# Rotary angles moved to GpSimd, parameter loads to SyncE, a residual add split, and transposes moved into the convolution's projection

## The edit

- The rotary angles are computed by GpSimd in 15 operations (each low-order subtraction as a multiply and a subtract), each but the last two waited for by the next; VectorE no longer does them.
- All parameter loads are issued by SyncE, ahead of the four `lambda` loads; GpSimd issues none.
- At the start, the second group of unread products grows from 10 to 22.
- After each of the first block's output projections, the residual add of chunk 1 is made in two parts (128 and 384 columns); TensorE waits for the first part ahead of the first transpose and for the second ahead of the next one; the unread products there go from 3 to 1.
- In `cc_mid` the unread products go from 14 to 5, and transposes 4 to 7 of `xn` move into the first tile of the output projection, one behind each of its first four blocks.

```diff
@@ SyncE
             sp.dma_start(slab_view(raw, streams[0], 1, 1), streams[0].src(0, 1)).then_inc(raw_landed[1], 16)
+            load_params(sp, par_landed)
             for k, name in enumerate(("a_lambda_q1_2", "a_lambda_q2_2", "a_lambda_k1_2", "a_lambda_k2_2")):
                 sp.dma_start(lvec[:, k:k + 1], A[name].rearrange("a d -> d a")).then_inc(lam_landed, 16)
-            load_params(sp, 0, par_landed)
@@ VectorE
-            first_angles()
             first_low(hi_half, 1, 0)
-            first_rests()
...
+            def residual_first(post):
+
+                dve.wait_ge(out_gained, 4 * post + 2)
+                for at, end in ((0, P), (P, 512)):
+                    op = dve.scalar_tensor_tensor(out=h_chunk(1)[:, at:end], in0=gained[1][:, at:end], scalar=orstd[:, 1:2],
+                                                  in1=h_chunk(1)[:, at:end], op0=ALU.mult, op1=ALU.add)
+                    op.then_inc(h_ready if at else h_first, 1)
...
                     factor(1)
-                    residual(B["post"], 1)
+                    residual_first(B["post"])
                     residual(B["post"], 2)
@@ GpSimd
-            load_params(pool, 1, par_landed_pool)
+            def first_angles():
+
+                pool.wait_ge(pos_landed, 32)
+                then(pool.tensor_copy(trig[0][:], pos_i[:]))
+                then(pool.tensor_scalar(trig[1][:], trig[0][:], freq[:, 0:1], None, ALU.mult))
+                then(pool.tensor_scalar(trig[0][:], trig[1][:], 1.0 / TWO_PI, ROUND, ALU.mult, ALU.add))
+                then(pool.tensor_scalar(trig[0][:], trig[0][:], ROUND, None, ALU.subtract))
+                for part in (PI_A, PI_B, PI_C):
+                    then(pool.tensor_scalar(trig[3][:], trig[0][:], part, None, ALU.mult))
+                    then(pool.tensor_tensor(trig[1][:], trig[1][:], trig[3][:], ALU.subtract))
...
+            first_angles()
@@ TensorE
-            warm_up(10)
+            warm_up(22)
...
+            def turn_back(k):
+
+                for t in range(2):
+                    mm = pe.transpose(ps[:, (0, 2, 1, 3)[k % 4], t * P:(t + 1) * P], xn[:, t, k * P:(k + 1) * P], ident[:])
+                mm.then_inc(cc_back, 1)
...
                         if n:
-                            keep_on(3)
-                            pe.wait_ge(h_ready, h0 + 2)
+                            keep_on(1)
+                            pe.wait_ge(h_first, pre.base["post"])
                         for k in range(2):
+                            if n and k == 1:
+                                pe.wait_ge(h_ready, h0 + 2)
                             turn_tokens(k, 1).then_inc(turned, 1)
...
                                 mm = mm3(out_chunk(n), hid_hi[:, k0 + k, c], hid_lo[:, k0 + k, c], wh[:, k, :], wl[:, k, :],
                                          k0 + k == 0 and ph.bias is None, k0 + k == kf - 1)
+                                if ph.prior.kind == "cc_mid" and j == 0 and t == 0:
+                                    pe.wait_ge(cc_silu, k + 1)
+                                    turn_back(k + 4)
...
-                    for _ in range(14):
+                    for _ in range(5):
                         pe.matmul(ps[:, 4, :], identb[:], maskb[:, 0:512], start=True, stop=True)
...
-                    for k in range(KD):
-                        pe.wait_ge(cc_norm, 4 if k >= 4 else 2)
-                        if k >= 4:
-                            pe.wait_ge(cc_silu, k - 3)
-                        elif k >= 2:
-                            pe.wait_ge(cc_norm, 4)
-                        for t in range(2):
-                            mm = pe.transpose(ps[:, (0, 2, 1, 3)[k % 4], t * P:(t + 1) * P], xn[:, t, k * P:(k + 1) * P], ident[:])
-                        mm.then_inc(cc_back, 1)
+                    for k in range(4):
+                        pe.wait_ge(cc_norm, 4 if k >= 2 else 2)
+                        turn_back(k)
```

More of the change, by code:

```diff
@@ L441, in build @@
         hot_landed = sem("hot_landed")
+        h_first = sem("h_first")
         raw_first = sem("raw_first")
-        par_landed, par_landed_pool = sem("par_landed"), sem("par_landed_pool")
+        par_landed, angle = sem("par_landed"), sem("angle")
         pos_landed, lam_landed, rel_landed = sem("pos_landed"), sem("lam_landed"), sem("rel_landed")
@@ L988, in mix2_tensor, with load_params @@
             project(15)
-        def load_params(eng, share, landed):
-            row, n = 0, 0
+        def load_params(eng, landed):
+            row = 0
             for name, rows in param_rows():
@@ L1009, in load_params @@
                 for dst, piece in pieces:
-                    if n % 2 == share:
-                        eng.dma_start(dst, piece).then_inc(landed, 16)
-                    n += 1
+                    eng.dma_start(dst, piece).then_inc(landed, 16)
         block = ctx.enter_context(nc.Block())
@@ L1492, in _ @@
             dve.memset(mark[:, 26:27], 0.0).then_inc(silu_ready, 2)
[L1494 to L1512, removed]
             def first_tables():
@@ L2033, in _, with then @@
         def _(pool):
-            load_params(pool, 1, par_landed_pool)
+            turns = [0]
+            def then(ins):
+                turns[0] += 1
+                ins.then_inc(angle, 1)
+                pool.wait_ge(angle, turns[0])
+            def first_angles():
[7 more added lines that the diff above has]
+                    then(pool.tensor_tensor(trig[1][:], trig[1][:], trig[3][:], ALU.subtract))
+                edge = 3.1415925
+                then(pool.tensor_scalar(trig[3][:], trig[1][:], math.pi / 2, None, ALU.add))
+                then(pool.tensor_scalar(trig[0][:], trig[3][:], math.pi, -TWO_PI, ALU.is_gt, ALU.mult))
+                then(pool.tensor_tensor(trig[3][:], trig[3][:], trig[0][:], ALU.add))
+                pool.tensor_scalar(trig[2][:], trig[1][:], edge, -edge, ALU.min, ALU.max).then_inc(arg_ready, 1)
+                pool.tensor_scalar(trig[3][:], trig[3][:], edge, -edge, ALU.min, ALU.max).then_inc(arg_ready, 1)
+            first_angles()
             for ph in phases:
@@ L2118, in _ @@
             pe.transpose(ps[:, 0, 0:KD], gain0_stage[:], ident[0:KD, 0:KD]).then_inc(par_turned, 1)
-            warm_up(10)
+            warm_up(22)
             def turn_params():
-                pe.wait_ge(par_landed, 16 * (n_par_loads - n_par_loads // 2))
-                pe.wait_ge(par_landed_pool, 16 * (n_par_loads // 2))
+                pe.wait_ge(par_landed, 16 * n_par_loads)
                 for t in range(n_par_tiles):
```

## What the kernel has to compute

```python
def rms_norm(x, gain): ...
# rotary angles, from the positions, for layers 0 and 3
ang = positions.astype(jnp.float32)[..., None] * inv_freq
cos, sin = jnp.cos(ang)[:, :, None, :], jnp.sin(ang)[:, :, None, :]

def conformer_conv_mixer(x, w_pw1, b_pw1, w_dw, b_dw, ln_g, ln_b, w_pw2, b_pw2):
    a, g = jnp.split(x @ w_pw1 + b_pw1, 2, axis=-1)
    h = a * jax.nn.sigmoid(g)
    h = causal_dwconv(h, w_dw) + b_dw
    h = jax.nn.silu(layer_norm(h, ln_g, ln_b))
    return h @ w_pw2 + b_pw2

def first_block(x, ...):
    h = x
    for i in range(DEPTH):                       # DEPTH = 4
        a = rms_norm(h, mix_norm_pre[i])
        m = ...                                  # the layer's mixer of a
        h = h + rms_norm(m, mix_norm_post[i])
        f = conv_ffn(rms_norm(h, ffn_norm_pre[i]), ffn_w_in[i], ffn_w_conv[i], ffn_w_out[i])
        h = h + rms_norm(f, ffn_norm_post[i])
    return h
```

## The kernel as it stood

| what | value |
|---|---|
| median of 3 runs | 2230.7 us |
| profiled execution, its own time | 2230.04 us |
| its span in the trace | 2228.2 us |
| TensorE matmul busy | 2176.5 us (98%) |
| VectorE busy | 1507.0 us (68%) |
| ScalarE busy | 1011.1 us (45%) |
| GpSimd busy | 475.0 us (21%) |
| chain that ended last, TensorE's part | 90% |
| granted clock 10 to 14, 14 to 18, 18 to 22 us | 0.83, 0.50, 0.81 |
| granted clock 900 to 905, 905 to 910 us | 1.00, 0.69 |
| issue to landing of a 1 MB weight slab, first 40 us (median of 4) | 6.4 us |
| GpSimd, one 128x256 f32 multiply | 766 ns |

### Its profile

The page is one execution under the profiler, slowest core; times in us unless marked ns, Lnnn a source line. Parts: engine busy times, 40 slices in busy tenths (PEclk is TensorE's granted clock), DMA queues, the critical chain, the costliest instruction groups (busy, mean ns, idle before and its releaser), DMA issues.

```text
span 2228.2 us, 43510 instructions
## 1 busy us (share of the span) xinstructions
PE 2176.5 (98%) x16324; PEld 1999.6 (90%) x16324; DVE 1507.0 (68%) x2455; ACT 1011.1 (45%) x1364; POOL 475.0 (21%) x514
## 2 busy tenths in 40 slices
PE   7999999999999999999999999999999999989999
PEld 7998779989899888799899977899799999769999
DVE  7884878847688667688588748788465455645553
ACT  4334555544455442555443345555443343444442
POOL 3220005500145232055122200155023100101330
PEclk9999999999999999999999999999999999889999
DMA  5555135564555643255645550355545555104554
GB/s 182 185 183 188 58 118 172 188 212 157 194 170 184 202 155 121 69 179 182 208 160 184 189 189 20 129 183 189 198 151 169 177 163 179 39 1 151 184 184 141
DMA packets 299904, 350.28 MB, mean 157 GB/s; under 512 B 7588, under 2 KB 254950, under 8 KB 299814
## 3 DMA queue, kind: packets, MB, share of 16 engines
q1 hardware_dynamic: 298070, 347.05, 47.5%
q10 hardware_dynamic: 1360, 1.77, 0.2%
q0 software_dynamic: 384, 0.24, 0.0%
HBM read 346.35 MB, written 2.68 MB: 157 GB/s over the span
## 4 chain that ended last, share of the span: by engine, by line
PE 90%; DVE 4%; ACT 3%; DMA 2%; issue 1%; ACTq 0%; SPq 0%; DVEq 0%
PE ps L2136 25%; PE ps L2138 25%; PE ps L2137 25%; PE ps L2498 2%; PE ps L2469 1%; PE ps L2445 1%; PE ps L2456 1%; ACT w_hi L1138 1%; DVE w_lo L1557 1%; PE ps L2230 1%; PE ps L2225 1%; PE ps L2226 1%; PE ps L953 1%; DMA raw<-in_ffn_w_in_dram 1%; DMA raw<-in_sc_w_in_dram 1%
## 5 line engine op out<-in xcount | busy, mean ns | idle before, releaser
L1557 DVE TENSOR_TENSOR w_lo<-raw,w_hi 128x2048 fp32r<-128x2048 f32 (+4 forms) x311 | 697.6, 2243 | 463.2 <-ACT w_hi L1138 463.1
L2136 PE MATMUL ps<-a_hi,w_hi 128*128 128x256 f32 (+1 forms) x3176 | 898.1, 283 | 5.3 <-DVE w_lo L1557 4.8
L2138 PE MATMUL ps<-a_hi,w_lo 128*128 128x256 f32 (+1 forms) x3176 | 897.1, 282 | 0.0
L2137 PE MATMUL ps<-a_lo,w_hi 128*128 128x256 f32 (+1 forms) x3176 | 897.0, 282 | 0.0
L1138 ACT CAST w_hi<-raw 128x2048 fp32r<-128x2048 f32 (+3 forms) x319 | 589.9, 1849 | 562.6 <-PE ps L2138 528.2
L2136 PEld LDWEIGHTS ps<-a_hi,w_hi 128*128 128x128 f32 x3176 | 600.3, 189 | 7.9 <-DVE w_lo L1557 5.1
L2138 PEld LDWEIGHTS ps<-a_hi,w_lo 128*128 128x128 f32 x3176 | 600.9, 189 | 0.0
L2137 PEld LDWEIGHTS ps<-a_lo,w_hi 128*128 128x128 f32 x3176 | 597.7, 188 | 0.1
L2046 POOL TENSOR_TENSOR hs<-sg,cv 128x256 f32<-128x256 f32 x88 | 67.4, 766 | 676.9 <-DVE cv L1882 676.9
L2053 POOL CAST hid_hi<-hs 128x256 f32 (+3 forms) x132 | 135.8, 1029 | 324.2 <-DVE hs L1928 309.9
L2138 PE MATMUL ps<-w_hi,hid_lo 128*128 128x512 f32 x480 | 189.8, 395 | 0.0
(11 more groups left out here) (339 smaller groups left out, 2755.5 us busy)
## 6 DMA issues: line engine op xcount, KB each, us to landing
raw<-in_ffn_w_in_dram SPq DMA_DIRECT2D x88, 1024.0 KB, 5.1
raw<-in_attn_w_qkv_dram SPq DMA_DIRECT2D x71, 1024.0 KB, 5.0
raw<-in_ffn_w_out_dram SPq DMA_DIRECT2D x32, 1024.0 KB, 5.0
raw<-in_ffn_w_gate_dram SPq DMA_DIRECT2D x22, 1024.0 KB, 5.1
raw<-in_ffn_w_up_dram SPq DMA_DIRECT2D x22, 1024.0 KB, 5.1
raw<-in_ffn_w_down_dram SPq DMA_DIRECT2D x16, 896.0 KB, 4.7
raw<-in_sc_w_in_dram SPq DMA_DIRECT2D x12, 1024.0 KB, 5.4
raw<-in_ffn_w_out_dram SPq DMA_DIRECT2D x16, 768.0 KB, 4.3
```

Source lines behind the costliest of these rows:

```text
L1557: dve.tensor_tensor(o, src, hi.bitcast(F32), ALU.subtract).then_inc(lo_ready, 1)
L2136: pe.matmul(o, wh, xh, start=start, stop=False)
L2137: pe.matmul(o, wh, xl, start=False, stop=False)
L2138: return pe.matmul(o, wl, xh, start=False, stop=stop)
```

## Measured

About level: a run takes 0.30% less time than it did.

Over 8 runs each, the kernel after took 2221.48 us (2218.82 to 2224.34) and the kernel before 2228.84 us (2224.41 to 2233.0). The ratio is 0.9970 with a 95% interval of 0.9959 to 0.9982, so the gain is 6.7 us (4.0 to 9.1). The profiled execution has a span of 2221.9 us.

What follows compares the result with a forecast made beforehand. TensorE was taken to set the time, busy for 98% of the span and carrying 90% of the chain. Gains of 4.3 + 1.5 + 1.7 = 7.5 us gave 2223.2 us, range 2218.5 to 2227.5 us.

Steps and rivals of the forecast that it cites:

- the step for the start: Start of the kernel: the 2.36 us TensorE wait before the first `a_lo` goes, and 1.5 us of it survives as gain.
- 1.8 us for the earlier Silu: Conformer layer: nine products fewer take about 2.0 us off, so Silu should start about 1.8 us earlier.
- The term of 4.3 us: Conformer layer: gain from fewer unread products and a projection that begins once the first block has gone through Silu, 4.3 us.
- the clock, 0.69 at 905 to 910 us before: Conformer layer, first tile of the projection: ScalarE's pace stretches the tile, and the clock may be low again.
- the delayed slab load: Start: SyncE's next weight load moves from 18.03 to about 22.5 us, the slab arriving near 29, about when ScalarE cast it.
- 1.7 us forecast: Split residual add: first transpose released about half a microsecond sooner, 1.7 us counted over the eight places.
- the waits for residual adds: Transposes between the stages: such waits cost 5.6 us in 10 times before the change.
- The forecast's way to a slower kernel: Start starved some 5 us, clock behind eight residuals about 0.5 us each; about 2236 us if conformer gain fails; slower: 0.03.

## Looking back

### Why the prediction came out near, and which step failed

The forecast was 2223.2 us, 7.5 us less than the 2230.7 us known then, as the sum of 4.3 us in the conformer layer, 1.5 at the start and 1.7 from the split residual add. The kernel took 2221.5 us beside 2228.8 us of the kernel before: 7.4 us less by the medians, 6.7 (4.0 to 9.1) by the ratio. The sum came out close although the step for the start failed. By the traces the parts are 3.9 us in the conformer layer, about 2 us from the split residual add and a loss of about 1.2 us at the start, together 4.7 us, which the interval allows as well as 7.5. That the median came out at 7.4 is in part luck.

**The main cause is the conformer layer.** Alone, its part took the kernel from 2228.1 to 2223.4 us, a ratio of 0.9982 (0.9971 to 0.9992), which is 4.0 us (1.8 to 6.5). It is the largest part by the traces; the times alone don't set it apart from the split residual add (3.6 us, 0.7 to 6.5). Before, 14 unread products and the bias products held TensorE until 902.4 us, and all eight pairs of transposes had to pass before the projection started, at 906.31. Now Silu starts 7.1 us behind the start of the convolution's transposes (898.92 - 891.78) instead of 9.0 (902.68 - 893.67), and the projection starts 8.7 us behind it (900.52 - 891.78) instead of 12.6. The forecast of 1.8 us for the earlier Silu was right: fewer unread products alone brought the first projection product forward by 1.9 us, and the moved transposes alone by 2.1 us. Both together brought it forward by 3.9 us, where 906.31 to about 902.5, 3.8 us, was forecast. The term of 4.3 us measured 3.9 us against the profiled execution of before.

**What the clock adds there differs between executions.** The forecast said the clock, 0.69 at 905 to 910 us before, might be low again. It wasn't: it was 1.00 in all five traces with either half of the conformer change. But the gain from it is not sure, since among the three traces without this part the clock stayed at 1.00 in one, and there the layer was only 2.2 us slower than with both halves (113.61 against 111.4 us from the first input product to the third slab of the projection) instead of 3.9. At equal clock, nearly all of this comes from the nine unread products fewer (1.8 us alone); the moved transposes alone give 0.4 us, as ScalarE's pace takes 1.6 of the 2.1 us back. The kernel with the moved transposes alone showed no gain by its time (0.2 us, -2.2 to 2.7), with fewer unread products alone 3.3 us (0.7 to 5.8). In the projection itself, the first 48 products take 12.77 us after and took 12.74 before: the half clock is gone, but ScalarE's pace, and a 0.55 us wait for the third slab's low part, take its time. The Trainium skill, page "TensorE: Matmul & The Clock Gate", section "What's actually happening", says that the clock has two states and that activity releases the lower one. The traces agree: matched products start 0.21 us apart where the granted clock is 0.50 and 0.12 us apart where it is 1.00.

**The step that failed: 1.5 us to survive at the start.** The forecast was that 1.5 us of the first wait would be left as gain. With the start's parts alone the kernel took 2226.9 against 2228.1 us, a ratio of 0.9998 (0.9986 to 1.0010), which is 0.4 us (-2.2 to 3.1); this alone would allow 1.5, so the traces decide. In them the weight products are counted from 0 in their order. The first half of the step held. The 2.36 us wait for the first low part went, the clock stayed at 1.00 from 10 to 18 us (0.83 and 0.50 in the profiled execution of before), and weight product 58 started at 23.1 us, against 26.6 to 29.0 us in the five traces with the old start, 3.5 to 5.9 us earlier. But TensorE then ran into VectorE's rotary products and waited 4.43 us until 34.33 us, and the clock was 0.57 from 34 to 38 us. By product 200 the mean start is 48.95 us in the two traces with the new start and 47.7 us in the five with the old one, so about 1.2 us is lost, not 1.5 gained, in a region where traces of the same start differ by 1.4 us. The half clock makes the loss: the product behind the long wait still starts 0.9 us sooner than with the old start (34.4 against 35.3 us, means), but from it to product 200 it takes 13.9 and 15.1 us, against 12.4 us in every trace whose clock stayed at 1.00 there.

The forecast gave the delayed slab load as harmless, since the slab would arrive near 29 us, "about when ScalarE casts it now". It was asked for at 22.25 us and its cast began at 27.82, 1.9 us sooner than in the profiled execution of before and 0.5 us sooner than in the earliest of the old start. The flaw was to measure this against the old schedule. A chain of its own starts at the angles: they run on GpSimd from 9.02 to 23.20 us (14.2 us, where 11.5 were forecast), ScalarE is idle 2.50 us for them, and its sine, root and table loads follow. Its cast of the third slab, VectorE's low part of it and the rotary tables come behind that, in this order, ahead of VectorE's rotary products, for which TensorE waits. This chain moved by 0.9 us in the mean (1.9 against the profiled execution of before) while TensorE moved by 4.8 (5.9). The load and the angles bind one behind the other: in the kernel after, ScalarE sat idle 0.74 us for the slab right before this cast, and 2.50 us for the angles before that. An estimate from these two waits: with the slab in time and the angles as they are, the cast would start at 27.1 us, and with faster angles alone still at 27.8. With the parameter loads shared again, the slab was asked for at 18.24 us and its cast still began only at 28.37; that kernel took 2221.6 us, a ratio of 0.9976, no better than after. But there the angles also started 1.5 us later (10.55 against 9.02 us), so that it isn't a clean test of the load. TensorE waited 2.53 us there, the clock stayed at 1.00, and product 200 came at 47.25 us, 1.0 us sooner than in the kernel after. So the late load alone isn't the cause. The angles' share is read from the traces; no kernel with all loads on SyncE and the angles back on VectorE was run.

**The split residual add: mechanism right, 1.7 us forecast, about 2 us by the traces.** Alone it took the kernel to 2224.1 us, a ratio of 0.9984 (0.9971 to 0.9997). The forecast spread the gain over eight places. Two of them gave nothing, as TensorE makes other sums there; the other six gave 0.3 to 0.75 us each in the kernel after (set, at 804 us, against the undisturbed 14.36 us of the kernel with the new start alone; against the same kernel the last place gives 0.4). VectorE's part did get longer (0.88 instead of 0.75 us), but VectorE had room. The forecast set the cost of the waits for residual adds at 5.6 us in 10 times. That sum adds the idle time of weight loads, which run beside products, and 2.28 us of it were one wait behind a late slab. Of the products alone it was 3.2 us, and 0.9 us in the kernel with the new start alone, where no slab was late there. It went up to 2.3 us in the kernel after, although the path got shorter: the unread products had filled what is now counted as waiting. The gain came from the path, as forecast, and not out of this sum.

**The forecast's way to a slower kernel.** It put 5 us for a starved start and 4 us for clock falls behind eight residual adds at about 2236 us, if the conformer gain failed as well. From 2230.7 us these make 2239.7 without the conformer gain and 2235.4 with it, so the condition doesn't fit the figure. The start lost about 1.2 us and not 5. At the six places where the residual add matters the clock was 1.00; at 319 us it fell, in two of the three kernels with the split, for which see below.

**Left open.** The three parts of the start weren't tried one by one. At 319 us the 66 products around the change of stage took 15.5 us in six traces, but 16.7 in the kernel after and 17.8 with the loads shared, where the clock was 0.50 from 318 to 321 us. Both kernels hold all parts of the change; no kernel with one part shows it. Whether the combination does this, or whether it varies between executions, wasn't tried.

### What to carry to other kernels

Before an engine's early work is moved off, follow the next chain to its end: TensorE came 4.8 us earlier in the mean, gave 3.9 of it back at the first wait behind ScalarE, VectorE and GpSimd, and lost the rest and more to the half clock behind that wait. Unread products that are to keep the clock up must end before what they wait for; nine fewer, with the work behind them started as soon as its first piece is ready, gave 3.9 us, or 2.2 us against an execution whose clock had stayed up. At differences of 0.3%, match the same products in several traces: two executions of the same code differed by 2.2 us at 803 us, which I had first taken for a gain.

### What the runs showed of the hardware

- Behind an idle stretch of TensorE of 4.43 and 4.67 us the granted clock was 0.57 and 0.50 from 34 to 38 us; behind one of 2.53 us at the same product it was 1.00. At half clock the same products took 1.5 and 2.7 us longer to product 200.
- GpSimd took 0.85 to 1.09 us for most one-input operations on 128x256 float32 and 0.40 us for three others (a rounding and the two clamps), where VectorE took 0.29 us. Two-input ones took 0.74 to 1.96 us against VectorE's 0.42 us. The Trainium skill, page "GPSIMD Engine Reference", section "Engine selection", puts two-input operations at about twice VectorE's time and one-input ones near line rate. The two-input times begin near that (0.74 against 0.42), but most one-input times here are about three times VectorE's, so the measurement decides.
- With the same code in the conformer layer, TensorE's clock fell there in two of three executions and stayed up in the third, worth 1.4 to 1.6 us over 48 products (12.74 and 12.60 against 11.16 us).
